# Three chunks of a weight stream are each loaded by two transfers of unequal rows

## The edit

```
+UNEVEN = {60: 120, 74: 126, 88: 117}
...
         def wait_loaded(eng, chunk):
             c = CHUNK_NO[chunk]
             first_use = sum(SLOT[i] == SLOT[c] for i in range(FIRST))
-            eng.wait_ge(raw_ready[SLOT[c]], 16 * (SLOT_USE[c] + 1 - first_use))
+            uneven = sum(SLOT[i] == SLOT[c] for i in UNEVEN if i <= c)
+            eng.wait_ge(raw_ready[SLOT[c]], 16 * (SLOT_USE[c] + 1 - first_use + uneven))
...
+                if c in UNEVEN:
+                    n = UNEVEN[c]
+                    sp.dma_start(raw[SLOT[c]][0:n, :], stream[c][0:n, :]).then_inc(raw_ready[SLOT[c]], 16)
+                    sp.dma_start(raw[SLOT[c]][n:P, :], stream[c][n:P, :]).then_inc(raw_ready[SLOT[c]], 16)
+                    continue
                 sp.dma_start(raw[SLOT[c]][:], stream[c]).then_inc(raw_ready[SLOT[c]], 16)
```

## The computation

```
proj = x @ w_in                                   # 1024 x 10240
out_a = (c_b * conv(c_c * c_h)) @ w_conv_out      # gated short convolution
out_b = rms_norm(diff_attention(q, k, v, rel_bias)) @ w_diff_out
out_c = attention(mq, mem @ w_mem_kv) @ w_mem_out
merged = ga * out_a + gb * out_b + gc * out_c     # g = sigmoid(gl + b_gate)
x = layer_norm(ALPHA * x + merged @ w_o)
f = square(relu(x @ w_mlp1)) @ w_mlp2             # 1024 x 4096 x 1024
x = layer_norm(ALPHA * x + f)
```

## Where the time went without the edit

| | before |
|---|---|
| median of 3 runs | 331.18 us (330.06 to 331.27) |
| profiled execution, its own time | 334.2 us |
| span of its slowest core (core 2) | 332.4 us |
| spans of the other cores | 327.6 to 331.0 us |
| median span of the dies (cores 0 to 3, 4 to 7) | 330.9 us, 329.1 us |
| granted clock of TensorE, mean of a core | 0.981 to 0.991 |
| TensorE matmuls busy | 304.1 us, 91% |
| VectorE, ScalarE busy | 107.9 us, 59.8 us |
| moved by DMA | 105.42 MB, 317 GB/s over the span |
| whole chunk, issue to landing, median | 27.3 us |
| chain of waits: TensorE, DMA | 75%, 21% |

### Its profile

One profiled execution on the slowest core, in us unless ns is written; L12 is line 12 of the kernel. 1 busy time (PEld: TensorE's weight loads), 2 busy tenths in 40 slices (PEclk: granted clock), 3 DMA queues, 4 the chain that ended last, 5 costly groups with the idle time before them and its releaser, 6 DMA issues.

```text
span 332.4 us, 4690 instructions; the slowest of 8 cores (327.6 to 332.4 us)
## 1 busy us (share of the span) xinstructions
PE 304.1 (91%) x1940; PEld 172.5 (52%) x1940; DVE 107.9 (32%) x230; ACT 59.8 (18%) x129; POOL 7.4 (2%) x21
## 2 busy tenths in 40 slices
PE   6999999999999999999999999999889976667693
PEld 3434464545445557777767798656255423313241
DVE  0008997684956664112111123222130000000003
ACT  1100062461011353223211122220000000000000
POOL 0000200000000000000004000000000000000000
PEclk9999999999999999999999999999979999989999
DMA  7999999999999999999999999999999999999931
GB/s 170 324 322 342 308 342 326 329 344 336 337 341 336 345 329 346 319 338 341 336 340 317 332 332 342 335 326 348 331 333 337 336 333 344 334 333 339 317 123 37
DMA packets 16980, 105.42 MB, mean 317 GB/s; under 512 B 2176, under 2 KB 2440, under 8 KB 4800
## 3 DMA queue, kind: packets, MB, share of 16 engines
q1 hardware_dynamic: 16464, 104.50, 94.0%
q0 software_dynamic: 480, 0.60, 0.7%
q10 hardware_dynamic: 16, 0.02, 0.1%
HBM read 104.83 MB, written 0.28 MB: 316 GB/s over the span
## 4 chain that ended last, share of the span: by engine, by line
PE 75%; DMA 21%; DVE 1%; issue 0%; ACTq 0%; DVEq 0%
PE acc L915 31%; DMA raw<-stream 20%; PE part L935 18%; PE part L1136 7%; PE part L915 6%; PE part L1172 2%; PE turn L1153 2%; PE turn L1101 1%; PE turn L1115 1%; PE turn L1108 1%; DMA gate_rows<-gate_in 1%; PE turn L1064 1%; PE turn L1125 1%; PE turn L1090 1%; PE turn L1070 1%; PE acc L1038 0%
## 5 line engine op out<-in xcount | busy, mean ns | idle before, releaser
L915 PE MATMUL acc<-raw,consts_sb 128*64 128x256 f32 x512 | 59.6, 383 | 0.0
L935 PE MATMUL part<-raw,raw 128*128 128x512 f32 x128 | 58.9, 620 | 0.0
L915 PEld LDWEIGHTS acc<-raw,consts_sb 128*64 128x64 f32 x512 | 35.1, 137 | 24.1 <-issue 8.3
L935 PEld LDWEIGHTS part<-raw,raw 128*128 128x128 f32 x128 | 25.1, 199 | 32.9 <-issue 32.7
L915 PE MATMUL part<-raw,h 128*64 128x512 f32 (+1 forms) x144 | 31.8, 574 | 9.1 <-DMA raw<-stream 9.0
L915 PE MATMUL acc<-raw,x 128*64 128x256 f32 x256 | 31.5, 395 | 7.6 <-DMA raw<-stream 7.5
L915 PEld LDWEIGHTS acc<-raw,x 128*64 128x64 f32 x256 | 18.5, 142 | 22.1 <-DMA raw<-stream 13.1
L780 DVE TENSOR_SCALAR stage<-acc 128x256 f32<-128x256 f32 x8 | 3.4, 425 | 70.3 <-PE acc L915 70.3
L915 PEld LDWEIGHTS part<-raw,h 128*64 128x64 f32 x144 | 9.4, 139 | 25.2 <-DMA raw<-stream 14.1
L831 DVE SCALAR_TENSOR_TENSOR near_ch<-raw,consts_sb,near_ch 128x512 f32<-128x512 f32 x28 | 18.8, 745 | 0.0
L831 DVE SCALAR_TENSOR_TENSOR near_cc<-raw,consts_sb,near_cc 128x512 f32<-128x512 f32 x28 | 18.8, 745 | 0.0
(11 more groups left out here) (162 smaller groups left out, 303.7 us busy)
## 6 DMA issues: line engine op xcount, KB each, us to landing
raw<-stream SPq DMA_DIRECT2D x95, 1024.0 KB, 27.3
raw<-stream SPq DMA_DIRECT2D x16, 256.0 KB, 9.3
skew<-bias_rows POOLq DMA_DIRECT2D x4, 136.0 KB, 9.5
consts_sb<-consts SPq DMA_DIRECT2D x1, 341.0 KB, 11.5
out<-rows SPq DMA_DIRECT2D x2, 128.0 KB, 1.8
onehot_sb<-bias_table SPq DMA_DIRECT2D x1, 73.0 KB, 13.7
gate_rows<-gate_in ACTq DMA_DIRECT2D x4, 5.0 KB
sides<-gate_in POOLq DMA_DIRECT2D x4, 1.0 KB, 6.5
```

The lines of the kernel that those rows point to most:

```text
L915: mm = pe.matmul(dst[a * T:(a + 1) * T], stationary[a], moving[a], start=start, stop=stop)
L935: mm = pe.matmul(part[f][:], w[:, cols], tile(raw[SLOT[CHUNK_NO["xT", half]]], k), start=half == 0 and k == 0, stop=half == 1 and k == KH - 1)
```

## Expected

The prediction took weight-stream transfers as the bound, with one late queue setting the end. Moving that end from 325.6 to 320.5 us takes 5 us off 331.2 us: 326.3 us, range 324.2 to 330.3 us.

## Measured

Slower: a run takes 2.9% more time than it did.

The change made the kernel slower: 340.72 us against 330.73 us, a ratio of 1.0292 (95% interval 1.0254 to 1.0330). In the profiled executions the slowest core's span grew from 332.4 to 338.9 us and the execution's own time from 334.2 to 340.8 us. That is 6.6 us; the profiled execution of the kernel before was itself 3 us above its median.

The account below looks back on a forecast made before the run.

Parts of the forecast that it names:

- priced a row at 0.39 us: In the weight stream, a 1,024 KB chunk takes 3.12 us, so one queue needs about 0.39 us per row.
- I take the laggard to be the last queue: At the stream's end, the queue some 5 us behind is the last, which loses 24 rows (9.4 us).
- the forecast 5 us: At the stream's end, the last landing moves from 325.6 to about 320.5 us, 5 us off 331.2 us.
- DMA sets the end: TensorE's last weight loads wait for one queue's pieces until 325.57 us; VectorE starts the last norm at 326.27 us.
- the cut into 15, 14 and 13 queues: Each transfer is cut into equal whole rows over as many queues as divide its count: 15, 14 and 13.
- forecast 7 us from the busy shares: Work left from 314 us, 4.5 us of all queues, would if spread evenly end at 318.5 us, 7 us earlier.
- The strongest way to the other side: The laggard is one of the first queues, gets five rows more and ends 2 us later, 333.2 us.
- The chance of slower, 0.06: For the whole kernel: slower 0.06, against faster by over 0.5% 0.83 and within 0.5% 0.11.

## Review

### Why the prediction was wrong

The change was forecast to save about 5 us (326.3 us), by taking rows off the queue that finished last. It cost 9.7 us. Two steps failed.

**The main cause is a cost that the prediction did not have: what a transfer of 120, 126 or 117 rows does to the throughput of all queues.** The prediction priced a row at 0.39 us, whichever queue brings it and whatever the transfer's shape. In the kernel before, where every transfer of the stream has 128 rows, an 8 KB packet takes 309 ns in the median. When the 120, 126 and 117 rows came in, the median packet took 492 to 560 ns over all cores, though all queues stayed busy. The slowest core moved 283, 248 and 230 GB/s for 10 us each in place of about 330. That is 7.4 us of transfer time on this core, and all 16 queues finished 5.0 us later in the mean of the cores.

The runs leave the row counts as the cause:

- One such chunk alone (126 + 2 rows) cost 2.9 us, with one dip in throughput where that chunk came in and none elsewhere.
- It is not the second transfer: with the same chunks in two transfers of 128 rows and half the columns the ratio was 1.0014.
- It is not the inequality: with 64 + 64 and 112 + 16 rows, the same number for every queue, the kernel was 3.2% and 2.4% slower.
- Nor is it, as far as could be tried, the spacing of the reads: with the rows of the three chunks 18 KB apart in HBM but one transfer of 128 rows each, the ratio was 0.9978.
- Nor is it the granted clock of TensorE, which was 0.81 for long stretches on four cores with the change. In the execution of 339.64 us it was lower on cores 4 to 7 (0.93 to 0.94 in the mean), and the slowest core was core 3 with 0.982. The clock explains about the 1.0 us by which the work behind the last landing grew in the profiled execution (1.7 us in place of 0.7).

That queues meet at one port of SBUF is the explanation that fits; it is argued and was not watched directly. The slower packets form a group of their own at 500 to 700 ns (49% of all 8 KB packets while the 126 rows came in, against 10% before), which is near 2 x 309 ns, as for two that share a port. The Trainium skill (DMA: Bandwidth & Descriptors, The descriptor swizzle) says that in a 128-partition transfer each engine writes one port, its rows being four and four that lie 32 partitions apart. If a queue takes 9 rows in a row instead, which no record here shows, it crosses from port to port, and 13 or 14 queues that have drifted apart would meet in just this way. They had drifted apart even in the kernel before: on its slowest core the first queue had finished its share of one piece at 310.5 us and the last at 321.0 us.

**"I take the laggard to be the last queue" was the second failure.** The prediction said that the rows did not show the number and went on as if they did. With small transfers of 15, 14, 13 ... rows behind the stream, which show when each of the last queues is done, the last queue was between 1.8 us ahead of the mean and 0.1 us behind it on all 8 cores. The latest, 2.4 to 5.1 us behind, was queue 13 on one core, 12 and 14 on one each, one of 9 to 11 on three and one of 0 to 6 on two. So 24 of the 47 rows that the change takes off the last three queues came from a queue that was early or on time (47 and not 48: queue 13 gives up 7, as it brings 9 rows of one chunk). Queues 0 to 12, to which the rows went, held the latest on six cores. After the change the latest queue was still 3.9 us behind the mean of its core, against 4.4 before.

The prediction also took one core for all. A lone queue, 4.9 us behind the next to last, stood on the slowest core only. On the other seven cores the last two queues were 0.0 to 1.4 us apart, and the last ended at up to 324.2 us. Had that one core been mended alone, the last landing of all would have moved from 325.5 to 324.2 us, and not to 320.5. Had the throughput stayed, little of the forecast 5 us would thus have come; that is argued, as no run has the one without the other.

What was right: DMA sets the end (the last work still waits for the last pieces), the cut into 15, 14 and 13 queues (15 more small packets, 63 - 48), and that the slowest core's last queue ends well behind an even finish (forecast 7 us from the busy shares; the landings gave 325.5 - 319.6 = 5.9 us on that core). The strongest way to the other side was named as five more rows on a late front queue, 333.2 us. The chance of slower, 0.06, was far too low for a change whose whole effect hung on one unread number.

### What to carry to other kernels

A load of 128 rows is not just 16 equal shares: which rows a queue gets counts too. A 1,024 KB chunk that came in transfers of another number of rows cost 2.6 to 3.6 us here (a third of what three cost), balanced or not, and three of them cost more than the lag of the latest queue (4.4 us). Where a chunk has to be split, splitting its columns cost nothing measurable (ratio 1.0014). Before rows are taken from a late queue, measure which queue is late: transfers of 15, 14, 13 ... rows with a semaphore each, put behind the stream, tell it, and on all cores, as the laggard may differ from core to core. A DMA share of 1.00 doesn't say that the transfers run at their full rate; read GB/s beside it.

### What was not expected of the hardware

The loss of one core can go with another's gain. In the kernel with 112 + 16 rows, core 5 fell to 208 GB/s from 290 to 300 us, and core 4 rose above the 336 GB/s of other stretches. Core 4 and then core 5 of it:

```profile
290.00:300.00 10.00, 8.18 (x46) 2.85 (x42) 0.38 (x1) 0.00 (x0) 0.00 (x0) 0.86 1.01 402
300.00:310.00 10.00, 8.14 (x50) 3.29 (x50) 0.47 (x2) 0.38 (x1) 0.00 (x0) 1.00 1.01 414
...
290.00:300.00 10.00, 5.43 (x24) 2.22 (x26) 0.42 (x1) 0.38 (x1) 0.00 (x0) 0.65 1.03 208
300.00:310.00 10.00, 7.94 (x24) 1.96 (x22) 0.00 (x0) 0.38 (x1) 0.00 (x0) 0.67 1.01 342
```

The span of core 4 was 324.7 us, shorter than any in the kernel with half columns on the same chip (329.4 to 332.9 us), while core 5 took 338.9 us. The queues of a core can thus move 414 GB/s, and 336 GB/s is not the limit of a core by itself. What sets it is open. The Trainium skill (DMA: Bandwidth & Descriptors, Bandwidth) says that two cores that stream from one HBM domain get about 358 GB/s each. Cores 4 and 5 together moved 610 and then 756 GB/s, so the trace shows no fixed sum, and that these two share a domain is not shown. With chunk 74 alone split, all 8 cores moved 351 to 366 GB/s at once in the 10 us after the dip. The time of the kernel, however, is that of the slowest core.

On four cores with the change (2, 3, 6 and 7 in the profile) the granted clock was at 0.81 for up to 46 us at a time from about 250 us on; in no other profile of this study was it. In the change's other executions some cores had a low mean clock too (0.93 to 0.94 on four cores in the two that took 340.62 and 339.64 us). Why is left open: the kernels with 64 + 64 and 112 + 16 rows were as slow and had no such stretches, but they ran on another chip.
